# The end of a layer: products during the wait for the output rows, halves combined apart, an earlier table load, and a last norm without its split

## What was changed

Behind the expert loop PE waits for the last pair's first two increments of `y_ready` only. It then does eight products into a bank that nobody reads (`W[0]`), and waits for the third increment ahead of the first scatter and for the fourth ahead of the third. ACT loads the root's table ahead of the squares, not behind them. At the last norm neither ACT nor DVE makes `a_hi` and `a_lo`.

```diff
-            def keep_clock(n):
+            def keep_clock(n, out=GB):
                 for _ in range(n):
-                    mm(GB[:, 0:S], ones, const[:, 0:S], start=True, stop=True)
+                    mm(out[:, 0:S], ones, const[:, 0:S], start=True, stop=True)
...
                 after = pe.snap(pairs_done)
-                pe.wait_ge(s["y_ready"], (after + l) * 4 + 4)
+                pe.wait_ge(s["y_ready"], (after + l) * 4 + 2)
+                keep_clock(8, W[0])
                 for i in range(4):
+                    if i % 2 == 0:
+                        pe.wait_ge(s["y_ready"], (after + l) * 4 + 3 + i // 2)
                     scatter((2 * i, 2 * i + 1), 1).then_inc(s["scattered"], 1)
                 norm_sum(W[2][:, 0:S], l * 3 + 3)
...
+                load_table(ACT.Sqrt)
                 for i in range(4):
                     act.wait_ge(s["added"], l * 4 + i + 1)
                     square(i)
                 norm_root(l + 1, 0, W[2])
-                round_h(l + 1)
+                if l + 1 < depth:
+                    round_h(l + 1)
...
-                norm(l + 1, 0, V_MIX, link, "plain_ready", H_H)
+                norm(l + 1, 0, V_MIX, link, "plain_ready", H_H if l + 1 < depth else None)
```

## What the kernel has to compute

```python
def _rmsnorm(x, g):
    xf = x.astype(jnp.float32)
    y = xf * lax.rsqrt(jnp.mean(xf * xf, axis=-1, keepdims=True) + EPS)
    return (y * g.astype(jnp.float32)).astype(x.dtype)

for l in range(DEPTH):                      # DEPTH = 2, 256 tokens, D = 1024
    h = _rmsnorm(x, norm_mix_g[l])
    ...
    x = x + _grouped_moe(_rmsnorm(x, norm_ffn_g[l]), w_router, b_router,
                         w_exp_gate[l], w_exp_up[l], w_exp_down[l])
return _rmsnorm(x, norm_final_g)
```

## Where the time went without the edit

| what | value |
| --- | --- |
| median of 3 runs | 1126.4 us (1125.31 to 1126.84) |
| the profiled execution | 1127.1 us, span 1125.3 us |
| PE busy | 1067.1 us (95%) |
| DVE busy | 967.2 us (86%) |
| ACT busy | 768.0 us (68%) |
| DMA | 287.88 MB, mean 256 GB/s |
| chain that ended last, by engine | PE 76%, ACT 14%, DVE 4%, issue 4%, DMA 1% |

### One profiled run, no edit

How to read it: one execution, slowest core, us unless ns; L and a number is a source line. 1 busy time by engine, 2 the same in 40 slices (tenths; PEclk the granted TensorE clock), 3 DMA queues, 4 the chain that set the end, 5 groups by cost and what they waited for, 6 DMA issues and landing times.

```text
span 1125.3 us, 17845 instructions
## 1 busy us (share of the span) xinstructions
PE 1067.1 (95%) x6676; PEld 952.9 (85%) x6676; DVE 967.2 (86%) x1097; ACT 768.0 (68%) x847; POOL 0.2 (0%) x4
## 2 busy tenths in 40 slices
PE   5999999999999999999899999999989999999995
PEld 4999999988787787878689999998878887877884
DVE  6999977566799999999968998756659999999997
ACT  5634563554789888998644454645558898988884
POOL 0000000000000000000000000000000000000000
PEclk9999999999899999999899999999989999999998
DMA  9644435432599999999825453544219999999980
GB/s 382 238 153 161 161 136 182 155 143 76 220 381 373 380 372 395 400 384 374 342 75 188 155 182 118 182 167 157 95 53 364 389 392 384 384 374 376 388 364 37
DMA packets 40386, 287.88 MB, mean 256 GB/s; under 512 B 4481, under 2 KB 4737, under 8 KB 5633
## 3 DMA queue, kind: packets, MB, share of 16 engines
q1 hardware_dynamic: 40320, 287.00, 66.9%
HBM read 285.93 MB, written 1.05 MB: 255 GB/s over the span
## 4 chain that ended last, share of the span: by engine, by line
PE 76%; ACT 14%; DVE 4%; issue 4%; DMA 1%; ACTq 0%; SPq 0%; DVEq 0%
PE bank L375 11%; PE bank L377 10%; PE bank L376 10%; ACT whi L675 9%; PE bank L620 9%; PE bank L621 8%; PE bank L599 5%; PE bank L550 4%; PE bank L542 3%; PE bank L633 3%; PE bank L634 3%; ACT gates L675 2%; ACT L687 1%; PE bank L392 1%; PE bank L390 1%
## 5 line engine op out<-in xcount | busy, mean ns | idle before, releaser
L950 DVE TENSOR_TENSOR wlo<-raw,whi 128x2048 fp32r<-128x2048 f32 x268 | 603.5, 2286 | 67.0 <-ACT whi L675 65.5
L675 ACT ACTIVATE whi<-raw 128x2048 fp32r<-128x2048 f32 x268 | 508.6, 1914 | 75.0 <-PE bank L377 37.3
L375 PE MATMUL bank<-a_hi,whi 128*128 128x256 f32 x960 | 276.6, 288 | 5.9 <-DVE a_lo L950 5.8
L377 PE MATMUL bank<-a_hi,wlo 128*128 128x256 f32 x960 | 271.6, 283 | 0.0
L376 PE MATMUL bank<-a_lo,whi 128*128 128x256 f32 x960 | 271.6, 283 | 0.0
L375 PEld LDWEIGHTS bank<-a_hi,whi 128*128 128x128 f32 x960 | 184.0, 192 | 9.8 <-DVE a_lo L950 4.7
L376 PEld LDWEIGHTS bank<-a_lo,whi 128*128 128x128 f32 x960 | 184.1, 192 | 1.2 <-issue 1.0
L377 PEld LDWEIGHTS bank<-a_hi,wlo 128*128 128x128 f32 x960 | 184.1, 192 | 0.0
L633 PE MATMUL bank<-whi,b_lo 128*128 128x512 f32 x256 | 109.8, 429 | 0.0
L634 PE MATMUL bank<-wlo,b_lo 128*128 128x512 f32 x256 | 100.6, 393 | 0.0
L1161 DVE SCALAR_TENSOR_TENSOR cz<-zp,vec,cz 128x256 f32<-128x256 f32 x240 | 97.6, 475 | 0.0
(11 more groups left out here) (212 smaller groups left out, 1680.3 us busy)
## 6 DMA issues: line engine op xcount, KB each, us to landing
raw<-experts_in SPq DMA_DIRECT2D x192, 1024.0 KB, 7.1
raw<-dense_in SPq DMA_DIRECT2D x76, 1024.0 KB, 5.0
qk<-mem_in SPq DMA_DIRECT2D x2, 1024.0 KB, 10.1
xT<-x_in SPq DMA_DIRECT2D x1, 1024.0 KB, 5.1
out<-tmp SPq DMA_DIRECT2D x4, 256.0 KB, 2.4
const<-constants_in SPq DMA_DIRECT2D x1, 730.5 KB, 6.4
const<-constants_in SPq DMA_DIRECT2D x1, 512.0 KB, 17.3
vec<-vectors_in SPq DMA_DIRECT2D x1, 282.0 KB, 6.6
```

The source lines that it names most:

```text
L375: mm(out, hi[:, w], src[0][:, x], start=k == 0, stop=False)
L377: m = mm(out, lo[:, w], src[0][:, x], start=False, stop=k == rows - 1)
L675: return activate(out, src, ACT.Copy)
L950: return ve.tensor_tensor(out, src, hi.bitcast(F32), ALU.subtract)
```

## On the chip

New time over old: 0.9977, so close to no change.

| what | before | with the change |
| --- | --- | --- |
| median of 14 executions each | 1125.68 us (1124.42 to 1127.6) | 1123.76 us (1120.52 to 1124.52) |
| ratio | | 0.9977, 95% interval 0.9970 to 0.9984 |
| the profiled execution, its span | 1127.1 us, 1125.3 us | 1122.95 us, 1121.0 us |
| mean granted clock of the profiled execution | 0.986 | 0.990 |
| PE, DVE, ACT busy | 1067.1, 967.2, 768.0 us | 1071.0, 964.1, 765.3 us |

The kernel is faster by 0.23%, or 2.6 us by the ratio; the two medians differ by 1.9 us. The forecast was 4.4 us.

A forecast was written before the change was run, and what follows sets the result against it. A chain through DVE, ACT and PE was taken to bound each layer's end, with no engine at its limit. Gains of 1.7 + 1.6 + 1.1 = 4.4 us gave 1122.0 us, range 1120.3 to 1124.0 us.

The forecast's parts named there:

- a clock that falls in spite of the products: Weaker case: only 0.65 us at each layer end and 1.1 us at the last norm are left, giving 1124.0 us.
- The scatters at full clock: Each layer's end: scatters start about 0.65 us earlier, need about 3.5 us, not 5.74, and end off the path.
- DVE as the next limit: Layer ends: DVE's 2.29 us subtraction holds the first addition, leaving 1.7 us (second layer) and about 1.6 us (first).
- The last norm: Kernel's end: leaving it unsplit takes two subtractions of 0.6 to 0.68 us off the last output quarter's path, about 1.1 us.
- The sum: Whole kernel: gains at the two layer ends and the last norm add, 1.7 + 1.6 + 1.1 = 4.4 us.
- Where the clock falls otherwise: Layer ends, if the clock falls despite the products: the scatters' earlier start by the half-wise combine still gives 0.65 us each.
- The table load: Ahead of the squares at layer ends: loading the root's table early only keeps the gain from being lost; no separate size.

## Looking back

### Why the prediction was right at each end and too large in the sum

The change made the kernel 0.23% faster, 1125.68 to 1123.76 us. In the traces the main cause is that eight spare products keep TensorE's clock at 1.00 while it waits for the last output rows. They shorten the ends of the two layers by 1.50 and 1.64 us, of which 1.01 us is lost again behind the first. The last norm without its split brings another 1.12 us.

It was forecast to take 4.4 us off, to 1122.0 us; 1.9 us came by the medians and 2.6 us by the ratio. The measured time lies in the stated range with some luck. It is 0.24 us inside the slow end, 1124.0 us, which stood for a clock that falls in spite of the products. The forecast started from the 1126.4 us of three executions, and the median of 14 was 0.7 us lower.

- **The scatters at full clock: right.** The prediction said that they would take about 3.5 us in place of 5.74, and end off the path. They took 3.72 us at a granted clock of 1.00, which was 0.50. With the spare products alone taken out they took 6.22 us at the second layer's end, and each stage from the last combine to the root was 1.50 to 1.64 us longer.
- **DVE as the next limit: right.** The prediction said that DVE's subtraction of a chunk, in its order ahead of the first addition, would let only 1.6 to 1.7 us of the 2.7 through. The first addition started at 1107.40, just behind the subtraction's end at 1107.36, and the stages got shorter by 1.67 and 1.77 us.
- **The last norm: right.** 1.1 us was forecast from two subtractions of 0.6 to 0.68 us, which by themselves add to 1.2 to 1.36. The last multiplication ends 1.19 us sooner behind the root, and from the root to the end it takes 1.12 us less. With that part alone the stage gains 1.15 us, and the kernel took 1125.07 us beside 1126.28.
- **The sum: the step that failed.** It added the three gains, 1.7 + 1.6 + 1.1, and took all else as unchanged. But the second layer's first products took 1.01 us back. TensorE's matmul engine (PE) is idle for 1.30 us ahead of them and waits for parts of the norm among them; with the change the clock fell to 0.50 there, about 570 to 574 us. From the root to the layer's first sigmoid it took 13.12 and 13.16 us in two profiles of the change, and 12.08 to 12.11 us in four profiles of kernels whose clock had already fallen at the scatters. So the low clock was not only removed, it was in part moved. That PE's little work there is the cause was shown by filling its idle time: with three more spare products behind the sum of squares, eleven and not eight, the clock stayed at 1.00, the stretch took 12.1 us again, and the kernel 1120.66 and 1120.40 us in two comparisons, 5.6 us under the kernel before. The same three products without those in the wait brought nothing that shows: 1125.09 us (ratio 0.9988), beside 1124.12 us (0.9984) without any of these products. The trace of before showed full clock through this stretch, and that was read as a property of the stretch rather than of what had come before it.
- **Where the clock falls otherwise: the step that wasn't made.** The prediction gave 0.65 us at each end to the earlier start of the scatters, should the clock fall in spite of the products. With the products taken out, the half-wise combine and the earlier table together brought 0.17 and 0.13 us, no more than these stages vary between profiles. At the second layer's end the scatters did start 0.61 us sooner behind the last combine, but took 6.22 us in place of 5.74, since by the windows of one us the clock rose about 5.1 us after their start and not 4.1. The sum of squares comes behind them in PE's order, and so started only 0.13 us sooner.
- **The table load: wrong, at no cost.** The prediction said that loading the root's table early keeps the gain from being lost. The squares end at 1108.12 + 2.43 = 1110.55; a load of 1.28 us behind them would end at 1111.83, still 0.7 us before the root starts at 1112.56. This is worked out from the trace; no run without the early load was made.

The Trainium skill ("TensorE: Matmul & The Clock Gate", section "A second HAM failure mode: psum-queue depth-cycling") tells of a kernel in which short idle times between groups of matmuls are enough to bring the clock down again and again. The traces of the changed kernel agree in so far as the clock fell at the second layer's first products with no idle time above 1.30 us there; in the three kernels with the same gap and no products in the wait it stayed up.

One part stays open. The stages that the change touches gain 3.5 us net in the traces, and the medians and ratios show 1.9 to 2.6 us. The time up to the last combine of the first layer, which no kernel here changes, spans 553.5 to 556.1 us over eight profiles, and the shortest two are those without a low clock near 20 us. The executions also differ in mean clock, 0.986 to 0.990 before and 0.990 to 0.994 with the change, so how often the clock falls in such places sets part of each median. Executions at the lowest mean clock of either kernel lie further apart: of 29 before, the 11 at 0.986 have a median of 1126.96 us, and of 11 with the change, the nine at 0.990 have 1123.87. That this makes up the missing 0.9 to 1.7 us is a reading, not shown: only the profiled executions tell where their clock was low. Nor do the medians resolve what the eight products bring by themselves: without them the kernel took 1124.12 us, with them 1123.63 in the same comparison, and the intervals of the two ratios overlap (0.9975 to 0.9993 and 0.9970 to 0.9987). For the same reason 1.8 of the 3.0 us that the three added products brought are seen in traces, and the rest isn't.

### What to carry to other kernels

Work that keeps the clock up across one wait should be followed on to the next sparse stretch: with neither filled the kernel took 1124.12 us, with the first alone 1123.63, with both 1120.66, and in another comparison with the second alone 1125.09. When a wait gets shorter, look in the trace for what stands behind it in another engine's order, here a DVE subtraction, and count only the time up to that. For gains of a few tenths of a per cent compare the durations of stages in several profiles, since untouched stages may vary by more than the gain.

### What the runs showed of the hardware

Where PE had the same 1.30 us idle ahead of the second layer's first products, the clock fell there only in the changed kernel, which had kept it up at the scatters, and to 0.50 in both of its profiles. In the kernel before, in the one with the last norm alone, and in the one with only the products in the wait taken out, it had fallen to 0.50 at the scatters and stood at 1.00 here. The granted clock stood at 0.50 or 1.00 in every stretch; values between are means of windows that hold both. The Trainium skill ("TensorE: Matmul & The Clock Gate", section "What's actually happening") states the same two levels, 1.2 and 2.4 GHz.

Work at the start of the kernel, the same in all of them, was done at a low clock in some executions and not in others. These are the windows from 15 to 20 us of the kernel before and then of the one with the last norm alone; the combine at the first layer's end came at 555.78 and 553.49 us.

```profile
15.00:20.00 5.00, 2.57 (x9) 1.79 (x8) 4.64 (x7) 3.05 (x4) 0.00 (x0) 0.83 1.02 429
```

```profile
15.00:20.00 5.00, 3.27 (x15) 2.91 (x16) 4.96 (x8) 2.94 (x3) 0.00 (x0) 1.00 1.00 421
```
